# A modulation sum moved behind the last gate product, and two output projections finished token block by token block

### What is the reference?

```python
# block 1, end of the mixers
merged = jax.nn.sigmoid(gate_a) * y_a + jax.nn.sigmoid(gate_b) * y_b
x = x + merged @ w_out[l]
x = x + peer_layer(rmsnorm(x, norm_ffn_g[l]), w_peer_q[l], ...)     # begins with xn @ w_peer_q
...
# block 2
mod = (c_act @ w_ada[l] + b_ada[l])[:, None, :]                      # six rows of 1024, from the input c alone
shift1, scale1, gate1, shift2, scale2, gate2 = jnp.split(mod, 6, axis=-1)
...
x = x + gate1 * (mixed @ w_out[l])
h2 = rms_norm(x, g_ffn[l]) * (1.0 + scale2) + shift2
x = x + gate2 * peer_ffn(h2, w_peer_q[l], ...)                       # begins with h2 @ w_q
```

### What was edited?

The fourth modulation sum stands behind the last of the gate products and no longer behind the sixth; its first four loads are sent ahead of the wait for the second branch's last product, and wait for the first branch's last product instead. In both output projections the units 2 and 3 are taken together, block after block, with a block's transposes behind the next block's products. The last block's transposes stand inside the first query product, between its first and second group. The split of the first query unit stands ahead of the last block's norm.

```diff
 def ada_load(e, w, s):
     if s >= 24:
-        w.wait_ge(*at_point("pv_pe", NB - 1))
+        w.wait_ge(*at_point("ps", ("wa", 3, 1)))
...
 def sp_join(e, w):
+    for s in range(24, 28):
+        ada_load(e, w, s)
     w.wait_ge(*at_point("pv_pe", NB - 1))
     sp_row(e, "ffn_gain", at_(14336, D), row("norm_ffn_g"))
-    for s in range(24, 28):
-        ada_load(e, w, s)
...
 def join_pe(e, w):
     for f in range(3, 8):
         gate_b_pe(e, w, f)
-        if f == 5:
-            ada_pe(e, w, 3)
+    ada_pe(e, w, 3)
...
-    for s in range(4):
+    for s in range(2):
         m = U["wo", s]
         v = unit(w, m)
         for blk in range(NB):
             rows_major(e, w, ("wo", s, blk), v, 256, blk, *([("used", m)] if blk == NB - 1 else []))
-            if (s, blk) == (2, 2):
-                ada_pe(e, w, 5)
-            if s == 3 and blk >= 2:
-                norm_p1.turn(e, w, blk - 2)
-    norm_p1.turn(e, w, 2)
-    norm_p1.turn(e, w, 3)
+    for blk in range(NB):
+        for s in (2, 3):
+            m = U["wo", s]
+            v = unit(w, m)
+            rows_major(e, w, ("wo", s, blk), v, 256, blk, *([("used", m)] if blk == NB - 1 else []))
+        if blk == 0:
+            ada_pe(e, w, 5)
+        if blk:
+            norm_p1.turn(e, w, blk - 1)
...
-def act_behind(self, e, w):
-    for b in range(NB):
+def act_behind(self, e, w, m):
+    for b in range(NB - 1):
         self.squares(e, w, b)
         self.root(e, w, b)
-        if b >= 2:
-            self.high(e, w, b - 2)
+        if b:
+            self.high(e, w, b - 1)
+    split_hi(e, w, m)
+    self.squares(e, w, 3)
+    self.root(e, w, 3)
     for b in (2, 3):
         self.high(e, w, b)
...
-def dve_behind(self, e, w, put):
+def dve_behind(self, e, w, put, m):
...
+    for b in range(NB):
+        put(2, b)
+        if b == 3:
+            split_lo(e, w, m)
+        put(3, b)
+        self.mean(e, w, b)
+        self.row(e, w, b)
+        if b in (1, 2):
+            self.low(e, w, b - 1)
+    for b in (2, 3):
         self.low(e, w, b)
...
 # first query unit of both expert layers
-cols_by_half(e, w, v, [(tag, "qp", 0), (tag, "qp", 1)], self.norm.tag, ("used", m))
+cols_by_half(e, w, v, [(tag, "qp", 0), (tag, "qp", 1)], self.norm.tag, ("used", m),
+             between=lambda: self.norm.turn(e, w, NB - 1))
```

More of the change, by code:

```diff
@@ L304, in cols_major, with cols_by_half @@
                 ("ps", key), *names)
-        def cols_by_half(e, w, wv, keys, tag, *names):
+        def cols_by_half(e, w, wv, keys, tag, *names, between=None):
             banks = [bank(w, key) for key in keys]
@@ L318, in cols_by_half @@
                         wv[0][:, cc, cols], wv[1][:, cc, cols], HTh[:, cc, tk], HTl[:, cc, tk])], *done)
+                    if (t, i) == (0, 0) and between is not None:
+                        between()
         def rows_major(e, w, key, wv, n, blk, *names):
@@ L541, in ada_dve @@
                 w.wait_ge(*at_point("ada", s))
+                if s == 24:
+                    w.wait_ge(*at_point("pv_pe", NB - 1))
                 if cc == 0:
@@ L1166, in sp_join @@
                     dm_x[b].sem, dm_x[b].up(("x2", b), by=16))
-            for m in range(U["wo", 0], U["p1q", 0]):
+            for m in range(U["wo", 0], U["wo", 3]):
                 load(e, w, m + R + 1)
@@ L1215, in join_act @@
                     e.activation(HTh[:, n, :], GT[:, n, :], ACT.Copy).then_inc(A.sem, A.up(("merged_high", n)))
-            for s in range(4):
+            for s in range(3):
                 split_hi(e, w, U["wo", s] + 1)
@@ L1242, in join_dve @@
                         V.sem, V.up(("merged",)))
-            for s in range(4):
+            for s in range(3):
                 split_lo(e, w, U["wo", s] + 1)
-                if s < 3:
-                    ada_dve(e, w, ADA_JOIN["wo", s])
+                ada_dve(e, w, ADA_JOIN["wo", s])
+                if s < 2:
                     for blk in range(NB):
@@ L1249, in join_dve @@
             ada_sums(e, w, 5)
-            norm_p1.dve_behind(e, w, lambda blk: joined(e, w, 3, blk))
+            norm_p1.dve_behind(e, w, lambda s, blk: joined(e, w, s, blk), U["p1q", 0])
         def joined(e, w, s, blk):
@@ L1404, in sp @@
                 e.dma_start(xbuf[0], X[:, 0, :]).then_inc(s.sem, s.up((tag, "x_saved"), by=16))
-                for m in range(U[tag + "q", 0], U[tag + "u", 0]):
+                for m in range(U[tag + "q", 0] - 1, U[tag + "u", 0]):
                     load(e, w, m + R + 1)
@@ L1577, in act @@
                 tag, nq = self.tag, self.nq
-                self.norm.act_behind(e, w)
+                self.norm.act_behind(e, w, U[tag + "q", 0])
                 for s in range(nq // 2):
@@ L2489, in mixed_sp @@
             modulated_sp(e, w, "p2n", 1, 8320, 10368, "g_ffn_2")
-            for m in range(U["wo2", 0], U["p2q", 0]):
+            for m in range(U["wo2", 0], U["wo2", 3]):
                 load(e, w, m + R + 1)
@@ L2507, in mixed_pe @@
                     mixed_turn(e, w, 0)
[L2508 to L2511, removed]
+            m = U["wo2", 1]
+            v = unit(w, m)
+            for blk in range(NB):
+                rows_major(e, w, ("wo2", 1, blk), v, 256, blk, *([("used", m)] if blk == NB - 1 else []))
+            for blk in range(NB):
+                for s in (2, 3):
+                    m = U["wo2", s]
+                    v = unit(w, m)
                     rows_major(e, w, ("wo2", s, blk), v, 256, blk, *([("used", m)] if blk == NB - 1 else []))
[L2513 to L2516, removed]
+                if blk:
+                    norm_p2.turn(e, w, blk - 1)
         def mixed_squares(e, w, blk):
@@ L2571, in mixed_dve @@
             w.wait_ge(*at_point("gate1"))
-            for s in range(4):
+            for s in range(3):
                 split_lo(e, w, U["wo2", s] + 1)
-                if s < 3:
+                if s < 2:
                     for blk in range(NB) if s else (3, 2, 1, 0):
                         mixed(e, w, s, blk)
-            norm_p2.dve_behind(e, w, lambda blk: mixed(e, w, 3, blk))
+            norm_p2.dve_behind(e, w, lambda s, blk: mixed(e, w, s, blk), U["p2q", 0])
         def mixed(e, w, s, blk):
@@ L2582, in mixed @@
             w.wait_ge(*V.now())
-            y = TB[:, blk % 2, 0:256]
+            y = TB[:, (s + blk) % 2, 0:256]
             e.tensor_tensor(y, psum(k)[:, 0:256], ga1[:, s * 256:(s + 1) * 256], ALU.mult).then_inc(
```

### What does the profiler show before the change?

The page is one execution under the profiler, slowest core; times in us unless marked ns, Lnnn a source line. Parts: engine busy times, 40 slices in busy tenths (PEclk is TensorE's granted clock), DMA queues, the critical chain, the costliest instruction groups (busy, mean ns, idle before and its releaser), DMA issues. The chain is left out here.

```text
span 3431.0 us, 46575 instructions
## 1 busy us (share of the span) xinstructions
PE 3300.0 (96%) x18767; PEld 2931.5 (85%) x18767; DVE 2678.4 (78%) x4627; ACT 1402.8 (41%) x1910; POOL 795.1 (23%) x532
## 2 busy tenths in 40 slices
PE   8999999999999999999999999899999899999998
PEld 7969779899999898888888876899999898888887
DVE  5557656379998995888888686669899896888888
ACT  4324732243333674333333446333333674333333
POOL 0000000004444321433332000003434330333332
PEclk9999999999999999999999999999999999999999
DMA  7302154249888999999996210238898999999996
GB/s 250 121 25 87 62 184 160 86 130 321 309 306 309 313 351 327 368 357 361 367 356 224 77 41 35 89 102 301 303 314 308 309 352 331 354 357 366 356 361 246
DMA packets 330794, 855.56 MB, mean 249 GB/s; under 512 B 22545, under 2 KB 188353, under 8 KB 297426
## 3 DMA queue, kind: packets, MB, share of 16 engines
q1 hardware_dynamic: 256850, 584.12, 48.9%
q0 software_dynamic: 73728, 268.47, 21.0%
HBM read 746.58 MB, written 105.93 MB: 248 GB/s over the span
## 5 line engine op out<-in xcount | busy, mean ns | idle before, releaser
L293 PE MATMUL ps<-ht_hi,parts 128*128 128x384 f32 (+2 forms) x5088 | 1371.1, 347 | 30.8 <-DVE parts L276 30.7
L276 DVE TENSOR_TENSOR parts<-ring,parts 128x2048 fp32r<-128x2048 f32 (+1 forms) x321 | 733.3, 2284 | 347.2 <-ACT parts L268 347.1
L293 PEld LDWEIGHTS ps<-ht_hi,parts 128*128 128x128 f32 x5088 | 932.7, 190 | 78.8 <-DVE parts L276 42.1
L268 ACT ACTIVATE parts<-ring 128x2048 fp32r<-128x2048 f32 (+1 forms) x321 | 614.3, 1914 | 821.9 <-PE ps L1568 675.3
L293 PE MATMUL ps<-ht_lo,parts 128*128 128x384 f32 (+2 forms) x2544 | 875.6, 344 | 0.0
L335 ACT ACTIVATE scr<-ps 128x384 f32<-128x384 f32 (+2 forms) x493 | 237.1, 503 | 912.7 <-PE ps L293 469.6
L1932 POOL DMA_INDIRECT scr<-in_p_rows_u,cst x256 | 402.9, 1574 | 890.3 <-DVE scr L1802 569.2
L1932 POOL DMA_INDIRECT scr<-in_peer_v,cst x256 | 375.8, 1468 | 752.9 <-DVE xres L1819 606.3
L1568 PE MATMUL ps<-parts,ht_lo 128*128 128x512 f32 x2304 | 527.4, 389 | 0.0
L1568 PE MATMUL ps<-parts,ht_hi 128*128 128x512 f32 x2232 | 511.1, 389 | 0.0
L1568 PEld LDWEIGHTS ps<-parts,ht_lo 128*128 128x128 f32 x2304 | 432.4, 188 | 89.8
(11 more groups left out here) (264 smaller groups left out, 2615.2 us busy)
## 6 DMA issues: line engine op xcount, KB each, us to landing
ring<-in_peer_u SPq DMA_DIRECT2D x128, 1024.0 KB, 7.2
ring<-in_peer_v SPq DMA_DIRECT2D x128, 1024.0 KB, 7.7
hbuf<-scr SPq DMA_DIRECT2D x128, 384.0 KB, 8.4
gbuf<-scr SPq DMA_DIRECT2D x96, 512.0 KB, 8.2
scr<-gbuf SPq DMA_DIRECT2D x64, 768.0 KB, 9.4
scr<-hbuf SPq DMA_DIRECT2D x64, 768.0 KB, 11.8
ring<-in_w_in SPq DMA_DIRECT2D x35, 1024.0 KB, 5.4
xres<-in_w_ada SPq DMA_DIRECT2D x24, 512.0 KB, 5.3
```

Of the source, the lines that this page charges most:

```text
L268: e.activation(halves(m)[0], slot_view(m)[:, 0:units[m][0]], ACT.Copy).then_inc(A.sem, A.up(("hi", m)))
L276: e.tensor_tensor(lo, slot_view(m)[:, 0:units[m][0]], hi.bitcast(F32), ALU.subtract).then_inc(V.sem, V.up(("lo", m), ("slot", m)))
L293: ins = e.matmul(ps, l, r, start=(i == 0), stop=(i == n - 1))
```

### How long did it take before?

| | |
|---|---|
| median of 3 runs | 3437.36 us (3437.13 to 3438.34) |
| the profiled execution | 3432.81 us, its span 3431.0 us |
| granted TensorE clock, mean | 0.985 of full speed |
| TensorE busy | 3300.0 us, 96% of the span |
| VectorE busy | 2678.4 us, 78% |
| ScalarE busy | 1402.8 us, 41% |

### What happened to the run time?

The kernel needs nearly the same time, 0.39% less.

The changed kernel takes 3422.74 us (median of 6 runs, 3418.53 to 3425.16), the kernel before beside it 3437.24 us (6 runs, 3431.52 to 3438.34). The ratio is 0.9961, with a 95% interval of 0.9950 to 0.9971: faster by 14.5 us by the medians, or 0.4%. Of the profiled executions, the span fell from 3431.0 to 3416.7 us.

A forecast was written before the change was run, and what follows sets the result against it. TensorE was taken to set the pace, held up only by VectorE. Gains of 7.5 us at the sum, 1.5 us and 3 us in the projections made about 12 us: 3426 us, between 3420 and 3432.

The forecast's parts named there:

- Some 9 us hang on the old place: Fourth modulation sum behind the sixth gate product: 5.8 us TensorE wait plus slow matmuls after it, roughly 9 us together.
- One to two us of it stay: Seventh gate product: still waits for its unit's rest from VectorE, leaving 1 to 2 us; gain there 7.5 us.
- The projections gain 1.5 us and 3 us: Both output projections: fewer transpose waits and less slow clock, minus new waits; net 1.5 us first, 3 us second.
- the first term: First output projection: net gain of 1.5 us, where transposes had waited 3.3 us.
- New waits come in: unit 3 is about 1.5 us late: Output projections: unit 3 needed one block after unit 2 begins, its split ending about 1.5 us late.
- The other new wait: Last block's norm, behind the query unit's split on VectorE: a wait, worst in the second projection; no size given.
- The way to a slower kernel: Split waits each over 2 us lower both projections' clock, and VectorE delays the second branch's units: 3443 us; slower, chance 0.04.
- All of it stands ahead of work that simply shifts: Work after the changed places: simply shifts earlier by the whole gain, about 12 us.

### Why was the prediction right, and where it was off?

The kernel took 3422.74 us, where 3426 us had been predicted within 3420 to 3432. The main cause of the gain is the fourth modulation sum. It had stood on TensorE's queue behind the sixth gate product, and waited there 5.8 us for an accumulator that VectorE was still adding to. With the sum and its first loads alone moved, the kernel took 3426.80 us beside 3434.62 us, 7.8 us of the gain. The rest comes from the ends of the two projections.

- *Some 9 us hang on the old place.* Right. With half of the sum's slices left out, so that nothing waited there, the stretch from the second branch's last copy to its products took 29.07 us instead of 38.65 us, 9.6 us less. The slow matmuls behind the wait were nearly two fifths of it: the same 65 instructions took 16.35 us at a granted clock of 0.77 and 12.74 us at 1.00.
- *One to two us of it stay, as the seventh gate product, now ahead of the sum, waits for its unit; gain 7.5 us.* The wait came, but this term was mostly too large. In the four profiled executions with the sum and its loads moved the product waited 1.53, 0.82, 0.51 and 0.19 us, and the stretch was 7.9, 8.6, 8.9 and 9.2 us shorter. The earlier loads have a part in this: with the loads sent late the wait was 2.47 us, and the stretch still 6.9 us shorter.
- *The projections gain 1.5 us and 3 us.* The sum is about right, the first term was too small: from VectorE's split of unit 3 to the copy of the first query product they became 2.34 and 2.69 us shorter. In the first, waits fell by only 0.83 us, 3.31 to 2.48 us, while matmuls that no longer ran at the slow clock gave 1.51 us. The prediction had allowed 1.5 to 3 us of slow clock for both projections; it was 2.9 us.
- *New waits come in: unit 3 is about 1.5 us late.* Right: 1.52 us in both projections.
- *The other new wait is for the last block's norm, behind the query unit's split on VectorE, and worst in the second projection.* This step failed. The last transposes waited only 0.33 and 0.73 us for that norm, as they stand inside the query product. TensorE waited for the split itself, ahead of the query product: 0.63 us in the first and 3.29 us in the second, where a row on VectorE is two operations (1.28 and 1.23 us). The wait that was feared had been given no size of its own, so that the net of the projections came out near is in part luck.
- *What makes the block order pay* was not told apart in the prediction. The last block's transposes inside the first query product have the main part in it. With them ahead of it again, TensorE waited 4.1 us and 8.7 us for the last norm, the kernel took 3432.16 us, only 2.5 us under before, and the ends of both projections took 2.1 and 2.8 us longer than before the change. In that run the query unit's split still stood ahead of the last norm; the block order with the split behind it was not run.
- *The way to a slower kernel: waits on splits over 2 us that lower the clock in both projections.* One wait was over 2 us, the 3.29 us. The clock of that stretch was still higher than before, 0.96 against 0.89, and the 3443 us of this way stand on no run.
- *All of it stands ahead of work that simply shifts.* Right within about 1 us: from the first query product of block 1 to block 2's second modulated gain the profiled kernel took 1540.18 us, against 1538.88 us before, and from block 2's first query product to the end 1205.20 us against 1206.10 us.

The three stretches together became 7.86 + 2.34 + 2.69 = 12.9 us shorter; the medians differ by 14.5 us, and in a second comparison on another set of runs, 3422.27 against 3435.74 us, by 13.5 us. The rest, up to 1.6 us, lies within the intervals.

### What carries over to other kernels?

A small operation on the bottleneck's queue that waits for a slower chain costs its wait, and can cost a slow clock behind it (here 5.8 and 3.6 us); place it behind work that doesn't depend on it, until its operand is ready. When a norm stands between two products, run its first blocks beside the first product, and give the engine the blocks of the second product that are ready while the last norm runs. Look for what that engine then waits for instead: here it was the weight unit split last, 3.29 us in the second projection. Read the slow matmuls with the waits: here they were 46% to 65% of what each of the three stretches gave back.

### What did the runs show of the hardware?

The same short wait costs more or less from execution to execution. Each of the kernels waits 1.22 us ahead of the first projection, right behind sixteen matmuls of one column each that take 1.84 us. In the six microseconds behind it the granted clock was 1.00 in two executions, 0.72 in five and 0.50 in one; a pair of matmuls that takes 0.40 us at 1.00 takes 0.63 us at half rate. The windows of these 6 us in, one after the other, the changed kernel, a second profiled execution of the same kernel, and the changed kernel with the sum's first loads sent late again:

```profile
539.47:545.47 6.00, 6.00 (x50) 6.00 (x51) 4.74 (x5) 1.02 (x1) 0.00 (x0) 1.00 0.81 297
```

```profile
542.77:548.77 6.00, 6.00 (x37) 6.00 (x38) 4.73 (x5) 1.03 (x1) 0.00 (x0) 0.72 0.82 289
```

```profile
544.33:550.33 6.00, 6.00 (x28) 6.00 (x29) 4.74 (x5) 1.02 (x1) 0.00 (x0) 0.50 0.84 293
```

In 6 us, TensorE did 50, 37 and 28 matmuls of the same kind; the first two are the same kernel. That is where 1.5 us of the profiled difference between before and after came from: chance, as one kernel shows both 1.00 and 0.72. It is also where 2.7 us of the distance between the kernel with late loads and the changed one lie; the 0.50 was seen in that one execution alone, in code that is the same in both, so that this too is chance is likely and not shown. The Trainium skill, "TensorE: Matmul & The Clock Gate", section 'Part 1: The HAM clock gate (the "warmup" mystery)', says that the number of slow matmuls with which one and the same kernel starts varies from run to run, with the phase of a free-running activity window at its start. These rows show one kernel vary from execution to execution in its midst; that the phase is the reason no run here shows.

Nor does the length of a wait alone settle it. With the late loads the seventh gate product waited 2.47 us, and the matmuls behind it ran at a granted clock of 1.00; before the change the last transposes of the first projection waited 2.43 us, and took 1.92 us, against 1.09 us at full rate. The stretch ahead of the change, too, differed by 5.4 us between two profiled executions of the same code: the second branch's last copy started at 461.15 us in the kernel before and at 466.52 us in the one whose projections alone were changed, with the same 2801 matmuls ahead of it, busy for 445.50 and 449.94 us. So two whole times that differ by a few us say less here than one stretch between the same two events.
